# Expert weights: seven units in one row of memory, moved in pairs

## The chip, the cores and the metric

The kernel runs on one core of a Trainium2 chip. The metric is device time in microseconds. Five engines work side by side and meet through semaphores: TensorE (PE; its weight loads are listed as PEld), VectorE (DVE), ScalarE (ACT), GpSimd (POOL) and SyncE (SP). SP issues nearly all transfers from memory (HBM) into the on-chip memory; 16 DMA engines carry them out. Everything here is 32-bit floating point.

## The reference

256 tokens of width 1024 pass through two networks. The first has two layers, each with a mixer of two attentions, a feed-forward part and a gated side input; in its second layer the feed-forward part is a mixture of 8 experts, of which each token uses 2. The second network has two layers of feed-forward, mixer and feed-forward, and a last norm. What the change touches is the mixture:

```python
def _swiglu(x, w1, w3, w2):
    return (jax.nn.silu(x @ w1) * (x @ w3)) @ w2

# _moe: every token goes to its two best experts, in blocks of one expert each
logits = (xt @ w_router).astype(jnp.float32)
top_v, top_e = lax.top_k(logits, TOP_K)          # TOP_K = 2 of 8
gates = jax.nn.softmax(top_v, axis=-1)
...
def run(args):
    xb, e = args
    return _swiglu(xb, w1[e], w3[e], w2[e])      # w1, w3: 1024 x 3584, w2: 3584 x 1024
yb = lax.map(run, (buf.reshape(n_blocks, EXPERT_BLOCK, D), block_e)).reshape(P, D)
y = jnp.zeros((T, D), x.dtype).at[stok].add(yb[dest] * sg[:, None].astype(x.dtype))
```

All 8 experts' weights are read once: 8 x 3 x 1024 x 3584 numbers of 4 bytes, 352 MB, half of what the kernel reads in all.

## The kernel before

The kernel is one straight program per engine, written out by hand in the order in which it runs; the waits stand in it by hand too. All weights pass through one tile, `weight_ring`, of four slots. For ordinary layers SP fills a slot at a time (`load`, L477) when TensorE has counted the slot's old contents as used.

For the experts the same memory is cut finer. An expert's hidden width, 3584, is cut into 28 **units** of 128 columns. A unit holds the pieces of w1, w3 and w2 for those columns, 3072 numbers in each of 128 partitions: 12 KB per partition, 1536 KB in all. Seven units make a **round** and lie in the ring at once (`expert_unit`, L428); four rounds make an expert, and 8 experts follow each other.

*The transfers.* The first round's seven are issued at L521, as ring slots come free from the layer ahead. Behind that, `load_round` (L522) issues unit q of each round when the same unit of the round before has been used: the wait at L525 is for the count `expert_used`. Each unit has a semaphore of its own, `expert_loaded[q]`. SP handles its waits and issues strictly in order. In memory the array `experts` holds one unit behind the other, each a block of 128 rows of 12 KB.

*TensorE.* For each expert `gather` (L806) first collects the up to 80 tokens that chose it, by 64 products with a table of ones and zeros, and ScalarE copies them out (L1461). Then `expert_rounds` (L817) runs over four rounds. In step q it waits for unit q's landing (L822), makes the **up** product of unit q (`chosen_up`, 64 matrix instructions at L838), and then the **down** product of unit q-1 (`chosen_down`, 32 at L848), which counts `expert_used` up by one. Between the two, ScalarE takes the silu of one half (L1451) and VectorE multiplies it with the other (L1877), while TensorE makes the next up product. The last down product of a round follows in a step of its own. After four rounds `expert_result` (L852) turns the sums and scatters them back to the tokens (L868), and the next expert's gather follows. During that border between experts no weight is used, while transfers go on as far as the ring has room.

If some expert had more than 80 tokens, another branch (`whole_up`, `whole_down`) would take all tokens through it; in the profiled execution it does not run.

The steps of the prediction rest on L521 and L526 (issues), L822 (waits for landings), L838 and L848 (the products).

Of the kernel before, what the change touches and what calls it, by code (L numbers as in the profile page):

```python
# [15 lines left out]
P = 128  # L16
# [10 lines left out]
DENSE_FF, EXPERT_FF, EXPERTS = 2816, 3584, 8  # L27
# [28 lines left out]
SLOTS = 4  # L56
# [4 lines left out]
EXPERT_UNIT = 3 * KT * P  # L61
EXPERT_UP = 2 * KT * P
ROUND = 7
EXPERT_UNITS = EXPERT_FF // P
ROUNDS = EXPERT_UNITS // ROUND
MIX1, PLE, MIX2 = 19, 3, 22
DENSE_START = MIX1 + PLE
MOE_START = DENSE_START + FFN_UNITS + MIX1 + PLE
# [144 lines left out]
def build(nc, a, out):  # L213

    with ExitStack() as ctx:
        def sb(name, words, dtype=F32):
            return ctx.enter_context(nc.sbuf_tensor(name, [P, words], dtype))

        ring = sb("weight_ring", SLOTS * UNIT)
# [138 lines left out]
        def new(name):  # L358
            return ctx.enter_context(nc.semaphore(name))

        loaded = [new(f"slot{i}_loaded") for i in range(SLOTS)]
        unit_used = new("unit_used")
# [24 lines left out]
        expert_loaded = [new(f"expert_unit{q}_loaded") for q in range(ROUND)]  # L387
        expert_used = new("expert_unit_used")
# [35 lines left out]
        def whole_unit_bank(which):  # L424

            return 4 if which == DENSE else 6

        def expert_unit(q):  # L428

            at = (2 * (MOE_START % SLOTS) + q) % (2 * SLOTS) * EXPERT_UNIT  # L430
            return ring[:, at:at + EXPERT_UNIT]

        def pair(jobs, name):

# [40 lines left out]
        @block.sync  # L475
        def _(sp):
            def load(c, turns, source, words=GEMM):  # L477

                if not (isinstance(turns, int) and c + SLOTS * turns < SLOTS):
                    sp.wait_ge(unit_used, c - SLOTS + 1 + SLOTS * turns)  # L480
                base = (c % SLOTS) * UNIT
                sp.dma_start(ring[:, base:base + words], source).then_inc(loaded[c % SLOTS], 16)

            def load_ffn(name, n, c0, turns):

                for u in range(FFN_STEPS):
                    load(c0 + u, turns, a[name + "_up"][(n * FFN_STEPS + u) * P:(n * FFN_STEPS + u + 1) * P, :])
                for d in range(DOWN_UNITS):
                    words = 2 * D * min(2, FFN_STEPS - 2 * d)
                    load(c0 + FFN_STEPS + d, turns, a[name + "_down"][(n * DOWN_UNITS + d) * P:(n * DOWN_UNITS + d + 1) * P, 0:words], words)  # L490

            for i in range(KT // 2):
                for place, name, words in ((arena, "xT", 2 * SEQ), (ring, "first_wide", 2 * 512)):
                    last = i == KT // 2 - 1 and name == "first_wide"
                    sp.dma_start(place[:, i * words:(i + 1) * words], a[name][0:P, i * words:(i + 1) * words]).then_inc(loaded[0] if last else x_loaded[i], 16)
            narrow = {1: ("latent1", KT * (LATENT - 512)), 8: ("w_uq", 3 * 768), 9: ("w_ukv", 2 * D), MIX1: ("ple_proj", 2 * D)}
            c = 0
            for l in range(LAYERS):
                wide = 0
                for u in range(MIX1 + PLE):  # L500
                    if c == 0:
                        wide += 1
                    elif u in narrow:
                        name, words = narrow[u]
                        load(c, 0, a[name][l * P:(l + 1) * P, :], words)
                    else:
                        at = l * 18 + (33 - wide if l == 1 and wide >= 16 else wide)
                        load(c, 0, a["first_wide"][at * P:(at + 1) * P, :])
                        wide += 1
                    c += 1  # L510
                    if c == 2:

                        sp.wait_ge(start_loaded, 16 * START_LOADS)
                    if c == SLOTS:
                        sp.dma_start(x_rows[:], a["x_rows"][:, :]).then_inc(start_loaded, 16)
                if l == 0:
                    load_ffn("dense", 0, c, 0)
                    c += FFN_UNITS
            for q in range(ROUND):
                sp.wait_ge(unit_used, MOE_START - SLOTS + 1 + q // 2)  # L520
                sp.dma_start(expert_unit(q), a["experts"][q * P:(q + 1) * P, :]).then_inc(expert_loaded[q], 16)  # L521
            def load_round(e, g):  # L522

                for q in range(ROUND):
                    sp.wait_ge(expert_used, ROUND * (ROUNDS * e + g) + q - ROUND + 1)  # L525
                    sp.dma_start(expert_unit(q), a["experts"][bass.ds((e * EXPERT_UNITS + ROUND * g + q) * P, P), :]).then_inc(expert_loaded[q], 16)  # L526

            with sp.Fori(1, ROUNDS) as g:
                load_round(0, g)
            with sp.Fori(1, EXPERTS) as e:  # L530
                with sp.Fori(0, ROUNDS) as g:
                    load_round(e, g)
            sp.wait_ge(expert_used, EXPERTS * EXPERT_UNITS)
            for l in range(LAYERS):
                turns = l * (LAYER2 // SLOTS)
                load_ffn("ffn1", l, BLOCK2, turns)

                for view_, name in ((wsT, "spatial_w"), (bs, "spatial_b")):
                    sp.dma_start(view_, a[name][bass.ds(l * P, P), :].rearrange("p (g t) -> p g t", g=A_GROUPS)).then_inc(s["params"].sem, 16)
                wide = 0  # L540
                for u in range(MIX2):
                    c = BLOCK2 + FFN_UNITS + u
                    if u == 3:
                        load(c, turns, a["swa_kv"][bass.ds(l * P, P), :], KT * 256)
                    else:
                        load(c, turns, a["second_wide"][bass.ds((l * (MIX2 - 1) + wide) * P, P), :])
                        wide += 1
                load_ffn("ffn2", l, FFN2_START, turns)
            sp.wait_ge(*s["mix"].by(LAYERS - 1))
            sp.dma_start(last_row, a["final_norm"][:, :]).then_inc(once["row_loaded"].sem, 16)  # L550
            for h in range(HALVES):
                sp.wait_ge(*once["g"].by(0, h + 1))
                sp.dma_start(out[h * P:(h + 1) * P, :], xn[:, h]).then_inc(once["stored"].sem, 16)
            sp.wait_ge(*once["stored"].by(0))
# [76 lines left out]
        def _(pe):  # L631
# [185 lines left out]
            def expert_rounds(e, up, down, ready=None):  # L817

                with pe.Fori(0, ROUNDS) as g:
                    for q in range(ROUND + 1):  # L820
                        if q < ROUND:
                            pe.wait_ge(expert_loaded[q], 16 * (ROUNDS * e + g + 1))  # L822
                            if q == 0 and ready is not None:
                                pe.wait_ge(*ready.by(e))
                            up(q).then_inc(moe["hidden"].sem, 1)
                        if q == 1:
                            pe.wait_ge(*route["cleared"].by(e))
                        if q > 0:
                            pe.wait_ge(*moe["gated"].by(e, ROUND * g + q))
                            down(q - 1).then_inc(expert_used, 1)  # L830
# [88 lines left out]
            for l in range(LAYERS):  # L919
# [74 lines left out]
                for name in ("dq0", "dq1", "dk0", "dk1", "dv0", "dv1"):  # L994
# [10 lines left out]
                    if l == 0 and name in ("dq0", "dq1", "dk0", "dk1"):  # L1005
                        i = ("dq0", "dq1", "dk0", "dk1").index(name)
# [45 lines left out]
                for i in range(MAPS1 + 3):  # L1052
                    for n in GATES1[i]:
# [3 lines left out]
                        at = n % 4 * P  # L1057
# [5 lines left out]
                    if i < MAPS1:  # L1063
                        pe.wait_ge(*banks_free(f"scores{i}", l))
                        for m in range(2):
                            if i < PAIRS1:
                                q, k = qT[0:MLA_QK, 2 * i + m, :], kT[0:MLA_QK, 2 * i + m, :]
                            else:
                                q, k = dqT[64 * m:64 * m + 64, i - PAIRS1, :], dkT[64 * m:64 * m + 64, i - PAIRS1, :]
# [348 lines left out]
        def _(act):  # L1418
# [27 lines left out]
            def expert_silus(e, tokens):  # L1446

                with act.Fori(0, ROUNDS) as g:
                    for q in range(ROUND):
# [1137 lines left out]
def tiles(w):  # L2587

    k, n = w.shape
    return w.reshape(k // P, P, n).transpose(1, 0, 2).reshape(P, -1)  # L2590
# [6 lines left out]
def network_units(w1, w3, w2, step=FF_STEP):  # L2597
    out = []
    for i in range(0, w1.shape[1], step):
        out.append(np.concatenate([tiles(w1[:, i:i + step]), tiles(w3[:, i:i + step]), tiles(w2[i:i + step])], axis=1))  # L2600
    return out
# [35 lines left out]
def arrange(i):  # L2637
# [4 lines left out]
    for l in range(LAYERS):  # L2642
# [12 lines left out]
        first_wide=np.concatenate(wide), latent1=np.concatenate(latent1), w_uq=np.concatenate(uq), w_ukv=np.concatenate(ukv),  # L2655
        ple_proj=np.concatenate([tiles(w) for w in i["w_ple_proj"]]),
        dense_up=dense_up, dense_down=dense_down,
        experts=np.concatenate([u for e in range(EXPERTS) for u in network_units(i["expert_w1"][0, e], i["expert_w3"][0, e], i["expert_w2"][0, e], P)]),
        pT=np.concatenate([tiles(np.ascontiguousarray(p[0].T)) for p in i["p"]]),
        ln_mix=np.concatenate([np.concatenate([repeated(i["ln_mix_g"][l]), repeated(i["ln_mix_b"][l])], axis=1) for l in range(LAYERS)]),  # L2660
        ln_ffn=np.concatenate([np.concatenate([repeated(i["ln_ffn_g"][l]), repeated(i["ln_ffn_b"][l])], axis=1) for l in range(LAYERS)]),
# [44 lines left out]
```

## Time and profile before

| | us |
|---|---|
| median of 3 runs (lowest to highest) | 3135.03 (3132.81 to 3135.41) |
| the profiled execution | 3133.49 |
| its span, first to last instruction | 3131.8 |
| TensorE busy in it | 3082.3 (98%) |
| VectorE busy | 1326.7 (42%) |
| ScalarE busy | 445.9 (14%) |

The profile lists one execution. A window's DMA share is the mean busy share of the 16 DMA engines, and GB/s is what they moved; granted clock 1.00 is TensorE's full speed. The chain is found by going back from the last instruction: each piece is followed by what it released. For a transfer the view of DMA issues gives the time from the issue to the landing, the moment at which its semaphore has its full count.

### The profile page before, as it was taken

The page shows a single profiled execution, that of the slowest core. Times are in us where ns is not written, and L with a number is a line of the kernel's source. Part 1 is how long each engine was busy: PE and PEld are TensorE (multiplying, and loading weights), DVE is VectorE, ACT ScalarE, POOL GpSimd, SP SyncE. Part 2 cuts the span into 40 slices and gives each one's busy share as a digit, 9 for nine tenths or more (in the row PEclk, how much of TensorE's full clock was granted, in tenths as well). Part 3 has the DMA queues.
Part 4 walks back from the last instruction along what each step waited for, and adds up shares of the span by engine and source line. Part 5 has one row for each costly group of instructions (what it writes and reads, how often), then busy time and mean ns, then how long its engine had stood idle before and what let it go on. Part 6 is the DMA issues. An engine that isn't in the chain of part 4 may idle for free.

```text
span 3131.8 us, 79620 instructions
## 1 busy us (share of the span) xinstructions
PE 3082.3 (98%) x36280; PEld 2622.5 (84%) x36280; DVE 1326.7 (42%) x2660; ACT 445.9 (14%) x1079; POOL 53.9 (2%) x87
## 2 busy tenths in 40 slices
PE   9999999999999999999998999999999999999998
PEld 6686894978599999999997967898995976999894
DVE  2252566543201110111014665754566565654465
ACT  1250000042111111111111001211100001111100
POOL 0000000000000000000000000000000000000000
PEclk9999999999999999999999999999999999999999
DMA  7434443432699999999996444433444444434442
GB/s 261 143 114 161 162 161 145 186 132 106 251 416 423 426 426 427 426 426 426 427 426 243 176 164 177 151 144 136 175 175 152 179 160 162 176 135 162 151 172 87
DMA packets 63239, 716.24 MB, mean 229 GB/s; under 512 B 7584, under 2 KB 9248, under 8 KB 11904
## 3 DMA queue, kind: packets, MB, share of 16 engines
q1 hardware_dynamic: 59328, 703.62, 57.0%
q0 software_dynamic: 1152, 8.02, 0.7%
q10 hardware_dynamic: 2624, 2.65, 0.4%
q8 instruction: 102, 1.67, 0.2%
q14 instruction: 33, 0.27, 0.0%
HBM read 711.38 MB, written 1.05 MB: 227 GB/s over the span
## 4 chain that ended last, share of the span: by engine, by line
PE 93%; DMA 4%; DVE 2%; ACT 1%; issue 1%; POOL 0%; SPq 0%; POOLq 0%; DVEq 0%; ACTq 0%
PE psum L647 50%; PE psum L838 13%; PE psum L768 10%; PE psum L848 7%; PE psum L904 4%; DMA weight_ring<-in_experts 4%; PE psum L1166 1%; PE psum L868 1%; PE psum L1259 1%; PE psum L813 1%; PE psum L685 1%; PE psum L681 1%; PE psum L975 0%; PE psum L680 0%; POOL statistics L566 0%
## 5 line engine op out<-in xcount | busy, mean ns | idle before, releaser
L647 PE MATMUL psum<-arena,weight_ring 128*128 128x128 f32 (+1 forms) x6752 | 938.6, 299 | 9.0 <-DVE arena L2302 5.3
L647 PEld LDWEIGHTS psum<-arena,weight_ring 128*128 128x128 f32 x6752 | 881.2, 192 | 53.4 <-issue 14.9
L838 PE MATMUL psum<-arena,weight_ring 128*64 128x80 f32 x14336 | 531.3, 233 | 8.8 <-ACT arena L1461 6.3
L838 PEld LDWEIGHTS psum<-arena,weight_ring 128*64 128x64 f32 x14336 | 510.0, 137 | 13.4 <-ACT arena L1461 7.6
L647 PE MATMUL psum<-weight_ring,arena 128*128 128x128 f32 (+4 forms) x3264 | 494.7, 309 | 2.7 <-DVE arena L2071 2.7
L647 PEld LDWEIGHTS psum<-weight_ring,arena 128*128 128x128 f32 x3264 | 431.4, 191 | 55.5 <-issue 34.3
L1877 DVE TENSOR_TENSOR arena<-arena,psum 128x80 f32<-128x80 f32 x224 | 53.4, 238 | 691.0 <-ACT arena L1451 691.0
L848 PE MATMUL psum<-arena,weight_ring 128*64 128x80 f32 x7168 | 281.7, 233 | 2.3 <-issue 2.3
L848 PEld LDWEIGHTS psum<-arena,weight_ring 128*64 128x64 f32 x7168 | 263.0, 137 | 2.7 <-issue 2.7
L1451 ACT ACTIVATE arena<-psum 128x80 f32<-128x80 f32 x224 | 53.4, 238 | 642.8 <-PE psum L838 642.8
L904 PE MATMUL psum<-weight_ring,arena 128*128 128x512 f32 x320 | 138.8, 592 | 0.0
L647 PE MATMUL psum<-arena 128*128 128x128 f32 (+3 forms) x1072 | 135.7, 279 | 0.0
L768 PE MATMUL psum<-weight_ring,arena 128*128 128x512 f32 x270 | 135.5, 592 | 0.0
L1766 DVE TENSOR_TENSOR weight_ring<-weight_ring,psum 128x256 f32<-128x256 f32 x50 | 21.1, 421 | 259.6 <-ACT weight_ring L1438 259.6
L647 PEld LDWEIGHTS psum<-arena 128*128 128x128 f32 (+1 forms) x1072 | 126.3, 185 | 2.1 <-issue 1.0
L768 PE MATMUL psum<-weight_ring 128*128 128x512 f32 x260 | 125.4, 592 | 0.0
L904 PEld LDWEIGHTS psum<-weight_ring,arena 128*128 128x128 f32 x320 | 60.3, 190 | 72.3 <-issue 72.2
L768 PEld LDWEIGHTS psum<-weight_ring 128*128 128x128 f32 x260 | 49.4, 190 | 62.2 <-issue 62.2
L768 PEld LDWEIGHTS psum<-weight_ring,arena 128*128 128x128 f32 x270 | 50.6, 190 | 60.3 <-issue 60.3
L647 PE MATMUL psum<-weight_ring 128*128 128x128 f32 x800 | 97.5, 275 | 0.0
L647 PEld LDWEIGHTS psum<-weight_ring 128*128 128x128 f32 x800 | 93.3, 192 | 0.0
L768 PE MATMUL psum<-arena,weight_ring 128*128 128x512 f32 x180 | 86.2, 592 | 0.0
(292 smaller groups left out, 2367.8 us busy)
## 6 DMA issues: line engine op xcount, KB each, us to landing
weight_ring<-in_experts SPq DMA_DIRECT2D x224, 1536.0 KB, 14.5
weight_ring<-in_ffn_up SPq DMA_DIRECT2D x44, 2048.0 KB, 7.7
weight_ring<-in_second_wide SPq DMA_DIRECT2D x42, 2048.0 KB, 7.8
weight_ring<-in_first_wide SPq DMA_DIRECT2D x35, 2048.0 KB, 8.8
weight_ring<-in_ffn_down SPq DMA_DIRECT2D x20, 2048.0 KB, 7.8
weight_ring<-in_dense_up SPq DMA_DIRECT2D x11, 2048.0 KB, 8.0
weight_ring<-in_dense_down SPq DMA_DIRECT2D x5, 2048.0 KB, 8.0
weight_ring<-in_ffn_down SPq DMA_DIRECT2D x4, 1024.0 KB, 5.2
```

Source lines behind the costliest of these rows:

```text
L647: m = pe.matmul(o, lhs, rhs, start=i == 0, stop=i == len(terms) - 1)
L681: return pe.matmul(o[:, P:MAP], q[:, P:SEQ], k, start=True, stop=True)
L685: m = pe.transpose(o[:, n * P:(n + 1) * P], weights[:, n * P:(n + 1) * P], ident[:])
L768: return pe.matmul(psum[:, bank], lhs, rhs, start=p == 0, stop=p == FFN_STEPS - 1, skip_group_check=True)
L813: mm = pe.matmul(psum[g * STRIP:(g + 1) * STRIP, 6 + k // 4, k % 4 * CAP:(k % 4 + 1) * CAP], X[:, h, at:at + STRIP], slots_hot[:, h, :], s ...
L838: mm = pe.matmul(psum[g * STRIP:(g + 1) * STRIP, q % 4, m * CAP:(m + 1) * CAP], w[:, m, k, g * STRIP:(g + 1) * STRIP], chosen[:, k, :], st ...
L848: mm = pe.matmul(psum[g * STRIP:(g + 1) * STRIP, 4 + k // 4, k % 4 * CAP:(k % 4 + 1) * CAP], w[:, at:at + STRIP], hT[:, q % 4, 0:CAP], sta ...
L868: m = pe.matmul(psum[:, 2 + 2 * h + n], tokens_hot[0:CAP, h, :], expert_rows[0:CAP, n * 512:(n + 1) * 512], start=True, stop=True)
L904: m = pe.matmul(banks(jobs, name)[:, n, :], lhs[:, k, half * P:(half + 1) * P], w[:, k, :], start=k == 0, stop=k == KT - 1, skip_group_che ...
L1166: m = pe.matmul(o, xT[:, k, h * P:(h + 1) * P], w[:, k, :], start=k == 0, stop=k == KT - 1, skip_group_check=True)
L1451: nc.scalar.activation(sil[:, q % 2, 0:tokens], psum[:, q % 4, 0:tokens], ACT.Silu).then_inc(moe["silu"].sem, 1)
L1877: v.tensor_tensor(hT[:, q % 4, 0:tokens], sil[:, q % 2, 0:tokens], psum[:, q % 4, apart:apart + tokens], ALU.mult).then_inc(moe["gated"].s ...
```

## The change

A round's seven units are put into one row of memory: for each of the 128 partitions, 7 x 12 KB = 84 KB lie side by side. They are moved by four transfers in the place of seven: units 0 and 1, units 2 and 3, units 4 and 5 (24 KB per partition, 3072 KB each), and unit 6 alone. SP issues a pair when both of its units of the round before have been used, so it waits for the count of the second. TensorE waits for a pair's landing ahead of its first unit and no longer ahead of its second. Ring, products, their order and the number of bytes are the same.

```diff
+EXPERT_LOADS = ((0, 1), (2, 3), (4, 5), (6, 6))
...
+        def expert_units(first, last):
+
+            at = (2 * (MOE_START % SLOTS) + first) % (2 * SLOTS) * EXPERT_UNIT
+            return ring[:, at:at + (last + 1 - first) * EXPERT_UNIT]
+
         def expert_unit(q):
 
-            at = (2 * (MOE_START % SLOTS) + q) % (2 * SLOTS) * EXPERT_UNIT
-            return ring[:, at:at + EXPERT_UNIT]
+            return expert_units(q, q)
...
-            for q in range(ROUND):
-                sp.wait_ge(unit_used, MOE_START - SLOTS + 1 + q // 2)
-                sp.dma_start(expert_unit(q), a["experts"][q * P:(q + 1) * P, :]).then_inc(expert_loaded[q], 16)
+            for first, last in EXPERT_LOADS:
+                sp.wait_ge(unit_used, MOE_START - SLOTS + 1 + last // 2)
+                sp.dma_start(expert_units(first, last), a["experts"][0:P, first * EXPERT_UNIT:(last + 1) * EXPERT_UNIT]).then_inc(expert_loaded[first], 16)
+
             def load_round(e, g):
 
-                for q in range(ROUND):
-                    sp.wait_ge(expert_used, ROUND * (ROUNDS * e + g) + q - ROUND + 1)
-                    sp.dma_start(expert_unit(q), a["experts"][bass.ds((e * EXPERT_UNITS + ROUND * g + q) * P, P), :]).then_inc(expert_loaded[q], 16)
+                for first, last in EXPERT_LOADS:
+                    sp.wait_ge(expert_used, ROUND * (ROUNDS * e + g) + last - ROUND + 1)
+                    sp.dma_start(expert_units(first, last), a["experts"][bass.ds((e * ROUNDS + g) * P, P), first * EXPERT_UNIT:(last + 1) * EXPERT_UNIT]).then_inc(
+                        expert_loaded[first], 16)
...
                         if q < ROUND:
-                            pe.wait_ge(expert_loaded[q], 16 * (ROUNDS * e + g + 1))
+                            for first, last in EXPERT_LOADS:
+                                if q == first:
+                                    pe.wait_ge(expert_loaded[first], 16 * (ROUNDS * e + g + 1))
...
-        experts=np.concatenate([u for e in range(EXPERTS) for u in network_units(i["expert_w1"][0, e], i["expert_w3"][0, e], i["expert_w2"][0, e], P)]),
+        experts=np.concatenate([np.concatenate(units[g:g + ROUND], axis=1) for units in (
+            network_units(i["expert_w1"][0, e], i["expert_w3"][0, e], i["expert_w2"][0, e], P) for e in range(EXPERTS)) for g in range(0, EXPERT_UNITS, ROUND)]),
```

SP's program in the loop over the rounds of experts 1 to 7, before (128x3072 is one unit, 128x6144 a pair; the count waited for is a register's, computed by the rows between):

```order
57 L526 ISA [waits expert_unit_used]
58 L526 DMA weight_ring<-in_experts 128x3072
59 L525 REGISTER_ALU
60 L526 ISA [waits expert_unit_used]
61 L526 DMA weight_ring<-in_experts 128x3072
62 L525 REGISTER_ALU
63 L526 ISA [waits expert_unit_used]
64 L526 DMA weight_ring<-in_experts 128x3072
```

and the same place now:

```order
49 L532 ISA [waits expert_unit_used]
50 L532 DMA weight_ring<-in_experts 128x6144
51 L531 REGISTER_ALU
52 L532 ISA [waits expert_unit_used]
53 L532 DMA weight_ring<-in_experts 128x6144
54 L531 REGISTER_ALU
55 L532 ISA [waits expert_unit_used]
56 L532 DMA weight_ring<-in_experts 128x6144
57 L532 ISA [waits expert_unit_used]
58 L532 DMA weight_ring<-in_experts 128x3072
```

Where seven waits with an issue each stood, four stand, and each of the first three issues moves two units behind one wait.

TensorE's program at the start of a round, before (L838 is an up product, L848 a down product):

```order
623 L824 REGISTER_ALU [waits expert_unit0_loaded]
624 L838 MATMUL psum<-arena,weight_ring 64x80 [waits route_columns]
625 L838 MATMUL psum<-arena,weight_ring 64x80 x31
626 L838 MATMUL psum<-arena,weight_ring 64x80 [waits expert_unit1_loaded]
627 L838 MATMUL psum<-arena,weight_ring 64x80 x31
628 L829 ISA [waits route_cleared]
629 L848 MATMUL psum<-arena,weight_ring 64x80 [waits expert_gated]
630 L848 MATMUL psum<-arena,weight_ring 64x80 x15
631 L838 MATMUL psum<-arena,weight_ring 64x80 [waits expert_unit2_loaded]
632 L838 MATMUL psum<-arena,weight_ring 64x80 x31
```

and now (L847 and L857 are the same two products):

```order
623 L833 REGISTER_ALU [waits expert_unit0_loaded]
624 L847 MATMUL psum<-arena,weight_ring 64x80 [waits route_columns]
625 L847 MATMUL psum<-arena,weight_ring 64x80 x63
626 L838 ISA [waits route_cleared]
627 L857 MATMUL psum<-arena,weight_ring 64x80 [waits expert_gated]
628 L857 MATMUL psum<-arena,weight_ring 64x80 x15
629 L847 MATMUL psum<-arena,weight_ring 64x80 [waits expert_unit2_loaded]
630 L847 MATMUL psum<-arena,weight_ring 64x80 x31
```

The wait for unit 1's landing is gone, and with it those for units 3 and 5 further on; units 0 and 1 start behind one wait, for their common landing. The products stand in the same order.

## Rows read from the trace of the kernel before

**Rows 1.** The page: busy time, then DMA share and rate in 40 equal slices.

```profile
PE 3082.3 (98%) x36280; PEld 2622.5 (84%) x36280; DVE 1326.7 (42%) x2660; ACT 445.9 (14%) x1079; POOL 53.9 (2%) x87
...
DMA  7434443432699999999996444433444444434442
GB/s 261 143 114 161 162 161 145 186 132 106 251 416 423 426 426 427 426 426 426 427 426 243 176 164 177 151 144 136 175 175 152 179 160 162 176 135 162 151 172 87
```

**Rows 2.** Busy time, clock, DMA share and rate of four stretches; columns in line one.

```profile
core 0: us, PE busy (x) PEld busy (x) DVE busy (x) ACT busy (x) POOL busy (x), PEclk, DMA share, GB/s
18.00:34.00 16.00, 16.00 (x79) 13.01 (x78) 4.47 (x21) 6.37 (x15) 1.76 (x4) 1.00 1.01 428
860.00:900.00 40.00, 37.56 (x1072) 37.08 (x1070) 2.62 (x11) 5.06 (x13) 0.00 (x0) 1.00 1.00 409
1000.00:1600.00 600.00, 590.38 (x16114) 570.04 (x16112) 70.36 (x223) 87.54 (x211) 0.00 (x0) 1.00 1.01 426
1672.00:1688.00 16.00, 9.82 (x29) 4.39 (x27) 10.60 (x16) 4.17 (x8) 2.58 (x5) 1.00 1.02 432
```

**Rows 3.** The chain in order of time, expert stage: start us, us, what.

```profile
955.92 4.65 PE psum L838 x128
...
1057.98 4.65 PE psum L838 x128
...
1263.76 4.65 PE psum L838 x128
...
1333.94 19.70 DMA weight_ring<-in_experts
...
1367.09 4.65 PE psum L838 x128
...
1573.69 4.65 PE psum L838 x128
...
1663.56 2.43 PE psum L838 x64
```

**Rows 4.** PE timeline, 1230 to 1360: start us, us, engine, line, operation, count.

```profile
1250.35 2.44 PE L838 MATMUL psum<-arena,weight_ring 128*64 128x80 f32 x64
...
1269.35 2.38 PE L838 MATMUL psum<-arena,weight_ring 128*64 128x80 f32 x64
1271.56 1.28 PE L848 MATMUL psum<-arena,weight_ring 128*64 128x80 f32 x32
1272.66 2.38 PE L838 MATMUL psum<-arena,weight_ring 128*64 128x80 f32 x64
...
1342.60 2.44 PE L838 MATMUL psum<-arena,weight_ring 128*64 128x80 f32 x64
...
1353.68 2.43 PE L838 MATMUL psum<-arena,weight_ring 128*64 128x80 f32 x64 [0.15 <-DMA weight_ring<-in_experts]
```

**Rows 5.** SP timeline, five issues of expert transfers: start us, us, line, transfer.

```profile
856.72 0.35 SPq L526 DMA_DIRECT2D weight_ring<-in_experts  x1
...
860.04 0.34 SPq L526 DMA_DIRECT2D weight_ring<-in_experts  x1
...
924.09 0.33 SPq L526 DMA_DIRECT2D weight_ring<-in_experts  x1
...
1269.80 0.33 SPq L526 DMA_DIRECT2D weight_ring<-in_experts  x1
...
1273.03 0.33 SPq L526 DMA_DIRECT2D weight_ring<-in_experts  x1
```

**Rows 6.** DMA issues, first, third, fourth of these, then all ffn_up: us to landing.

```profile
weight_ring<-in_experts SPq DMA_DIRECT2D x1, 1536.0 KB, 6.2
...
weight_ring<-in_experts SPq DMA_DIRECT2D x1, 1536.0 KB, 15.3
...
weight_ring<-in_experts SPq DMA_DIRECT2D x1, 1536.0 KB, 10.0
...
weight_ring<-in_ffn_up SPq DMA_DIRECT2D x44, 2048.0 KB, 7.7
```

## The prediction

> **What bounds the kernel now.** I read the page's slices first: TensorE is busy 98% of the span, and in slices 11 to 21 (some 820 to 1650 us) the DMA engines are at nine tenths or more with 426 GB/s; elsewhere they are about half idle [rows 1]. The change touches only that stretch, the experts, so the question is which of two nearly full resources decides there. The windows give 1.01 of DMA share over 1000 to 1600 us, with TensorE busy for 590.38 of 600 us at the full clock [rows 2].
>
> The chain in order of time settles it. The piece "L838 x128" is the first up product of an expert, so the distance of two such pieces is the time of one expert. From expert 1 to expert 2 it is 1057.98 - 955.92 = 102.06 us; from expert 4 to 5 it is 1367.09 - 1263.76 = 103.33 us, and there the chain ends in a transfer: issued at 1333.94, 19.70 us long, TensorE starting 0.04 us behind it at 1353.68 [rows 3, 4]. A unit is 12 KB in 128 rows, 1.573 MB; at 426 GB/s that is 3.69 us, and the up products that wait for landings start (1353.68 - 1342.60) / 3 = 3.69 us apart [rows 4]. 28 units x 3.69 = 103.3 us. So TensorE needs 102.06 us for an expert and the transfers 103.3: the transfers bound the stage by a little over 1%, and the 7 units of buffer just keep the DMA queue filled across an expert's border, where TensorE spends some 10 us on other work. How nearly they do so: the first issue behind the border, at 1269.80, lands 10.0 us later, while an issue into an empty queue, at 856.72, lands after 6.2 [rows 5, 6]. So the queue still held 3.8 us of work at that point.
>
> **What the change does, part by part.** Write the units of a round as 01, 23, 45 (pairs) and 6.
>
> Fewer, longer rows: 128 transfers for 224, and 24 KB rows for 12 KB. The trace has no 24 KB row. The nearest rows are stretches that move 16 KB rows with a full queue: 428 GB/s over 18 to 34 us, 432 over 1672 to 1688 (a window's edges count whole packets, so these scatter), beside 426 for 12 KB [rows 2]. If a row costs a fixed amount beside its bytes, going from 12 to 24 KB saves twice what 12 to 16 KB does: (428 - 426) / 426 x 2 = 0.94% of a pair's 7.38 us, 0.07 us; the 432 gives 0.21 us; the bounds are 0.21 saved and, since the differences are within the scatter, 0.1 us lost. I take 0.07, from the longer-lived saturated stretch that agrees with the full share.
>
> The Trainium skill, "DMA: Bandwidth & Descriptors" (Bandwidth, and Anatomy of one DMA) advises large batches because each DMA pays a fixed part of about 2 us; by that figure alone 96 transfers fewer would give back an estimated 192 us. The trace differs for a filled queue, where 3.69 us lie between landings and no 2 us besides [rows 4]; the fixed part shows only on an empty one.
>
> Coarser waiting, which the trace lets me price. Two things shift against the queue at the border.
> - SP issues pair 01 when unit 1 is used, not unit 0: at 1273.03 in the place of 1269.80, 3.23 us later [rows 5].
> - In the last round of an expert, where TensorE waits for landings, it now waits for 45 together and then does 4, 5 and 6 at its own pace, 3.32 us each (1275.98 would follow 1272.66, which follows 1269.35 by 3.31 [rows 4]). It reaches unit 6 at 6.64 us behind the landing of 45, whereas unit 6 itself lands 3.69 us behind it: 2.95 us later than now.
> Together 6.2 us, against the 3.8 us that the queue held. The queue runs dry for about 2.4 us at every border. That is the term that nothing hides: the stage is transfer bound, so each dry microsecond is a microsecond of the span.
>
> The same as a closed cycle, from one expert's 45 of the last round to the next one's:
> - TensorE's leg, landing of 45 to the issue of the next expert's second 01: 0.04 + 6.64, then unit 6's up product to that issue as in the trace, 1250.35 to 1273.03 = 22.68 [rows 4, 5]; 29.36 us. Inside it lie the expert's result, the gather, three up products and two down products (the second from 1271.56 on), all unchanged.
> - A start on an empty queue: 6.2 - 3.69 = 2.5 us; the ffn_up transfers, 2.097 MB, give 7.7 - 4.92 = 2.8 [rows 6]. I take 2.6; 2.5 and 2.8 are the bounds.
> - From there 9 pairs and 2 single units land back to back: 20 x 3.69 = 73.8, less 9 x 0.07: 73.2.
> Sum 105.1 us, against 103.33. It exceeds TensorE's own 102.06, so the cycle is consistent: TensorE waits about 3.0 us per expert, at units 2 and 4 of the last two rounds.
>
> Expert 0 is the same leg begun by its first reuse of the ring: 01 is issued at 860.04 instead of 856.72 [rows 5]. Before, the 20 units behind the first took until 924.09 + 15.3 = 939.39, from 856.72 + 6.2 = 862.92: 76.5 instead of 73.8, so 2.7 us are lost there to other things, which the 409 GB/s of 860 to 900 also shows [rows 2, 5, 6]; I keep them. 860.04 + 2.6 + 73.2 + 2.7 = 938.5, then 0.04 + 6.64 and 13.41 from unit 6 to the next expert (1250.35 to 1263.76 [rows 3, 4]): expert 1 starts at 958.6, 2.7 us late.
>
> Sum: six cycles bring expert 7 to 958.6 + 630.8 = 1589.4 (1573.69 now), and its last unit 6 lies 105.1 - 13.4 = 91.7 us on, at 1681.1, against 1663.56 [rows 3]: 17.5 us later. Everything behind hangs on that unit through TensorE, which is the chain there too, and the next stage's first load waits for the same count, so nothing gives it back. The start of the stage has cover: the first round's transfers wait for the same slots as before and are needed only behind the gather; unit 0 landing with unit 1 costs nothing there, and if that cover were gone it would cost one unit, 3.69 us. SP's issues cost a third of a microsecond each, and SP waits anyway. The profiled execution took 3133.49 us (span 3131.8); with 17.5 it is 3151.0, and against the median 3135.03, 1.5 us above it, 3152.5 us.
>
> **Rivals.**
> - Faster, because longer rows and fewer transfers raise the rate. For it: the transfers do bound the stage. It needs 9 x saving to exceed the 2.4 us of dry queue, 0.27 us per pair, beyond even the 432 GB/s row; and TensorE's own pace caps the gain: 955.92 + 6 x 102.06 brings expert 7 to 1568.28, 5.4 us earlier, and 1.2 more come in expert 7 itself. About 3129 us. A version of the same: only the first of the two shifts counts (3.2 < 3.8), the queue stays filled, and 12 x 0.07 x 7.5 = 6 us are gained. Against: the second shift follows from the order of TensorE's waits.
> - No change: the empty queue costs less than its 2.5 us, since it empties only just before the next issue. At 0.7 us the cycle would be 103.2, which is today's; 3131 to 3141 us. Against: both empty starts of the trace pay it in full.
> - Slower by far: rows now lie 84 KB apart, and reading pieces of such rows could be slower than reading 1.5 MB in one run. Its place is the 73.2 us leg; it decides from about 1% on. At the 4% by which the 409 GB/s stretch falls short [rows 2], the leg grows by 2.9 us, eight times: 17.5 + 24 = some 42 us, 3177 us; at 2% 3164. Against: nothing in the trace reads worse for its layout.
> [...]
>
> **How the numbers follow.** The forecast 0.71, faster 0.07, no change 0.09, far slower 0.13. About the forecast: no saving per pair adds 9 x 0.07 x 8 = 5 us, 0.1 lost adds 12; 0.21 saved takes 10; a start of 2.8 adds 1.6, 2.5 takes 0.8; without the 2.7 us of expert 0 it is 2.7 less. Its own range is 3143 to 3164. The range for 8 in 10 is 3143 to 3167: it drops the faster and unchanged cases and the far end of the third rival. A difference that a measurement of this kernel can tell from none is 0.2%, 6.3 us: faster 0.07, same 0.09, slower 0.84.
>
> **What would show it.** In the profile after: experts 105 us apart in the chain, from expert 1 on already; DMA share over 1000 to 1600 us at about 0.98 and the rate near 419 GB/s (28 x 1.573 MB / 105.1); the first issue behind each border landing about 9.9 us after it, that is at once (2.6 + 7.3); TensorE waiting on transfers about 1.7 us at unit 2 and 0.7 at unit 4 in an expert's last round, and hardly at unit 6. If experts are 102 to 103 us apart and the DMA share stays at 1.01, the dry queue is wrong. If the share stays full while experts are over 106 us apart, the layout slows the transfers.

## The result, and the profile after

| | before | after |
|---|---|---|
| median of 4 runs, us (lowest to highest) | 3134.59 (3132.81 to 3135.41) | 3163.65 (3161.26 to 3164.79) |
| ratio, with its 95% interval | | 1.0091 (1.0078 to 1.0104) |
| span of the profiled execution | 3131.8 | 3162.9 |
| first up product of expert 0 to the last of expert 7 | 850.76 to 1663.56: 812.8 | 853.96 to 1693.24: 839.3 |

The change makes the kernel slower by 29.1 us, where 17.5 were forecast. The expert stage alone grew by 26.5 us. The rest of the span's 31.1 us is 3.2 us by which the stage began later and 1.4 in what follows it.

The page after, with the lines that answer to [rows 1]:

```profile
PE 3089.5 (98%) x36280; PEld 2624.7 (83%) x36280; DVE 1326.1 (42%) x2660; ACT 445.4 (14%) x1079; POOL 53.6 (2%) x87
...
DMA  7434443433699999999996444434444444534442
GB/s 255 144 113 160 160 169 146 175 133 111 251 415 406 409 417 421 408 410 428 414 409 269 172 168 160 175 134 160 160 160 168 165 171 156 188 120 163 154 177 87
```

TensorE is busy for only 7.2 us more, and the rate in the slices of the experts falls from 426 GB/s to between 406 and 428. Busy time of the engines in stretches of the kernel after, to be read against [rows 2], then four single microseconds behind one border:

```profile
860.00:900.00 40.00, 36.98 (x1054) 36.50 (x1052) 2.61 (x11) 3.89 (x12) 0.00 (x0) 1.00 0.88 359
1000.00:1600.00 600.00, 572.48 (x15548) 550.83 (x15544) 68.83 (x217) 83.22 (x203) 0.00 (x0) 1.00 0.98 417
...
1077.00:1078.00 1.00, 1.00 (x35) 1.00 (x32) 0.24 (x1) 0.15 (x1) 0.00 (x0) 1.00 0.06 25
1078.00:1079.00 1.00, 1.00 (x36) 1.00 (x34) 0.00 (x0) 0.00 (x0) 0.00 (x0) 1.00 0.00 0
...
1087.00:1088.00 1.00, 1.00 (x36) 1.00 (x34) 0.24 (x1) 0.11 (x1) 0.00 (x0) 1.00 0.72 221
1088.00:1089.00 1.00, 1.00 (x35) 1.00 (x32) 0.00 (x0) 0.00 (x0) 0.00 (x0) 1.00 0.85 319
```

The share over 600 us is 0.98, down from 1.01. The two lines with 0.06 and 0.00 are the hole that the prediction spoke of: hardly a packet starts between 1077 and 1079 us, and SP issues the next pair only at 1078.16, in the middle of it. The two lines ten microseconds on show a second, shallower dip that it did not speak of.

The chain of the kernel after in order of time, to be read against [rows 3]:

```profile
1068.90 4.65 PE psum L847 x128
...
1175.13 4.65 PE psum L847 x128
...
1281.55 4.65 PE psum L847 x128
...
1387.85 4.65 PE psum L847 x128
...
1600.15 4.65 PE psum L847 x128
...
1671.31 15.20 DMA weight_ring<-in_experts
```

Experts are now 106.2 to 106.4 us apart here (106.23, 106.42, 106.30; the next one, not shown, 105.92), not 103.33 and not the 105.1 of the forecast. SP's first three issues behind the border ahead of expert 2, from its timeline (start us, us, line, transfer):

```profile
1078.16 0.33 SPq L532 DMA_DIRECT2D weight_ring<-in_experts  x1
...
1084.79 0.33 SPq L532 DMA_DIRECT2D weight_ring<-in_experts  x1
...
1091.43 0.33 SPq L532 DMA_DIRECT2D weight_ring<-in_experts  x1
```

and their landings, from the view of DMA issues (the last number: us from the issue to the landing), to be read against [rows 6]:

```profile
weight_ring<-in_experts SPq DMA_DIRECT2D x1, 3072.0 KB, 9.8
...
weight_ring<-in_experts SPq DMA_DIRECT2D x1, 3072.0 KB, 11.7
...
weight_ring<-in_experts SPq DMA_DIRECT2D x1, 3072.0 KB, 12.4
```

Issue and landing time added give landings at 1088.0, 1096.5 and 1103.8. The first is the forecast to a tenth: 2.6 for the empty start and 7.3 for the pair. The third lies 7.3 behind the second, the pace of a filled queue. But the second lies 8.5 behind the first, though it was issued 3.2 us before the first had landed. The first two landings behind the seven borders, those ahead of experts 1 to 7, are 8.2 to 8.9 us apart: 0.9 to 1.6 us too many each time. The second dip in the windows lies just there: between 1087 and 1089 us, around the first landing at 1088.0 and 2 to 4 us behind the second issue at 1084.79, the DMA engines have too little to do. They run short before the landing is counted, so the time to the landing is more than the work that they still hold.

TensorE's waits for landings in that expert's last two rounds (PE timeline; in brackets the idle time before):

```profile
1122.17 2.43 PE L847 MATMUL psum<-arena,weight_ring 128*64 128x80 f32 x64 [0.98 <-DMA weight_ring<-in_experts]
...
1129.48 2.44 PE L847 MATMUL psum<-arena,weight_ring 128*64 128x80 f32 x64 [0.45 <-DMA weight_ring<-in_experts]
...
1147.77 2.43 PE L847 MATMUL psum<-arena,weight_ring 128*64 128x80 f32 x64 [1.44 <-DMA weight_ring<-in_experts]
...
1155.08 2.43 PE L847 MATMUL psum<-arena,weight_ring 128*64 128x80 f32 x64 [0.45 <-DMA weight_ring<-in_experts]
```

They stand at units 2 and 4 of both rounds, as forecast, 3.3 us an expert.

### The profile page after: what moved, and what is told of

Same layout as the page of the kernel before. It is cut to its first block, busy times and chain, and to the rows that moved or that the text cites. A ratio compares the mean times of both kernels' runs of the same rounds, so it can differ in the third digit from the quotient of the medians.

```text
span 3162.9 us, 79245 instructions
## 1 busy us (share of the span) xinstructions
PE 3089.5 (98%) x36280; PEld 2624.7 (83%) x36280; DVE 1326.1 (42%) x2660; ACT 445.4 (14%) x1079; POOL 53.6 (2%) x87
## 4 chain that ended last, share of the span: by engine, by line
PE 89%; DMA 8%; DVE 1%; ACT 1%; issue 1%; POOL 0%; SPq 0%; POOLq 0%; DVEq 0%; ACTq 0%
PE psum L654 50%; PE psum L847 11%; PE psum L775 10%; DMA weight_ring<-in_experts 8%; PE psum L857 6%; PE psum L913 4%; PE psum L1175 1%; PE psum L877 1%; PE psum L1268 1%; PE psum L820 1%; PE psum L692 1%; PE psum L688 1%; PE psum L984 1%; PE psum L687 0%; PE psum L1242 0%
## 5 line engine op out<-in xcount | busy, mean ns | idle before, releaser
L847 PE MATMUL psum<-arena,weight_ring 128*64 128x80 f32 x14336 | 531.5, 233 | 32.2 <-DMA weight_ring<-in_experts 25.8
L847 PEld LDWEIGHTS psum<-arena,weight_ring 128*64 128x64 f32 x14336 | 509.5, 137 | 38.7 <-DMA weight_ring<-in_experts 30.8
L857 PE MATMUL psum<-arena,weight_ring 128*64 128x80 f32 x7168 | 281.5, 233 | 2.9 <-issue 2.9
L857 PEld LDWEIGHTS psum<-arena,weight_ring 128*64 128x64 f32 x7168 | 262.8, 137 | 3.2 <-issue 3.2
## 6 DMA issues: line engine op xcount, KB each, us to landing
weight_ring<-in_experts SPq DMA_DIRECT2D x32, 1536.0 KB, 17.5
```

The lines of the kernel that those rows point to most:

```text
L847: mm = pe.matmul(psum[g * STRIP:(g + 1) * STRIP, q % 4, m * CAP:(m + 1) * CAP], w[:, m, k, g * STRIP:(g + 1) * STRIP], chosen[:, k, :], st ...
L857: mm = pe.matmul(psum[g * STRIP:(g + 1) * STRIP, 4 + k // 4, k % 4 * CAP:(k % 4 + 1) * CAP], w[:, at:at + STRIP], hT[:, q % 4, 0:CAP], sta ...
```

## The experiments

The prediction's own arithmetic (reserve 3.8 us against two shifts, a start on an empty queue 2.6 us, nothing more for the transfer behind it) is the **first form** in what was expected. **N** is the theory that the profile after suggested: an issue that comes too shortly before the landing ahead of it costs something even though the queue is not empty, and the less of that **lead** it has, the more. Further rivals are named where they stand. Ratios are to the kernel before on the same chip.

### The layout alone

`layout_singles` is the kernel after with rows of 84 KB in memory, but seven transfers of one unit:

```diff
-EXPERT_LOADS = ((0, 1), (2, 3), (4, 5), (6, 6))
+EXPERT_LOADS = tuple((q, q) for q in range(ROUND))
```

> The rows of 84 KB stay, but each unit is moved and waited for alone, as before the change. Theory W (the coarser waiting starves the transfers): the layout costs nothing, experts 103.3 us apart, transfers 3.69 us, the time that of before, 3134.6 us within 5. Rival L (reading 12 or 24 KB pieces of rows 84 KB apart is slower, above all when transfers start anew): much of the 29 us stays, 3150 us or more, with landings more than 3.69 us apart.

Measured: 3134.87 us, ratio 1.0002 (0.9992 to 1.0011). Its window of the same stretch reads as before:

```profile
1000.00:1600.00 600.00, 590.65 (x16134) 570.71 (x16130) 70.18 (x223) 87.32 (x211) 0.00 (x0) 1.00 1.01 426
```

The pitch of 84 KB costs nothing for pieces of 12 KB, and the section without the border shows pairs of 24 KB at full rate. The rival "slower by far", by slower rows, falls.

### The two waits, together and one by one

These three take the kernel before, its layout and its seven transfers, and coarsen only the waits: SP's, TensorE's, or both.

```diff
# sp_waits, both_waits
-sp.wait_ge(expert_used, ROUND * (ROUNDS * e + g) + q - ROUND + 1)
+sp.wait_ge(expert_used, ROUND * (ROUNDS * e + g) + min(q | 1, ROUND - 1) - ROUND + 1)
# pe_waits, both_waits
-pe.wait_ge(expert_loaded[q], 16 * (ROUNDS * e + g + 1))
+if q % 2 == 0:
+    for landing in range(q, min(q + 2, ROUND)):
+        pe.wait_ge(expert_loaded[landing], 16 * (ROUNDS * e + g + 1))
```

> Memory, rows and the seven transfers of before; only the waiting is that of the pairs: SP issues units 0 and 1 when 1 is used, and so on, and TensorE waits for both landings of a pair. Rival L: the time of before, 3134.6 us. Theory W in the form of the prediction (only an empty queue costs, 2.6 us at each border): without the longer rows' 0.07 us a pair, experts 105.7 us apart, the stage 20 us longer than before, 3155 us. Theory W in a second form, N (a transfer that is issued with less than about 5 us of work ahead of it is late too: 2.6 us at a lead of 0, 1.3 at 2.6, nothing at 5): experts 106.8 us apart, the stage 30 us longer, 3164 us.

> Before, with only SP's coarser waits (units 0 and 1 issued when 1 is used, and so on); TensorE waits for each unit alone. The first form of theory W: 3.23 us later against 3.8 us in the queue, no empty queue at the borders, experts 103.3 us apart from expert 3 on, the stage 1.5 us longer, 3136 us. Second form N: the queue gets near to empty and that costs 1.2 us a border, experts 104.5 us apart, the stage 10.6 us longer, 3145 us.

> Before, with only TensorE's coarser waits (both landings of a pair ahead of its first up product); SP issues each unit when it is free. First form: 2.95 us later against 3.8 us in the queue, experts 103.3 us apart from expert 3 on, the stage 1 us longer, 3136 us. Second form N: experts 104.4 us apart, the stage 9.7 us longer, 3144 us.

Measured: both 3165.9 us, ratio 1.0094 (1.0077 to 1.0110); SP's alone 3143.17, 1.0026 (1.0016 to 1.0036); TensorE's alone 3140.25, 1.0017 (1.0007 to 1.0027). So the whole loss comes from the waits: with them and with the short transfers of before, the kernel is 31.4 us slower, as much as with the change. And they do not add up: alone they cost 8.7 and 5.8 us, together over twice the sum, since either one alone still leaves some of the reserve. With TensorE's alone experts are 103.3 us apart at most borders, as before; with SP's alone they are 103.8 to 104.3 apart.

The chain of both_waits, experts 107.2 us apart:

```profile
1176.34 4.65 PE psum L840 x128
...
1283.50 4.65 PE psum L840 x128
```

What a short lead costs can be read from issues and landings behind the border ahead of expert 3. In pe_waits the first issue had 3.30 us of lead (issue 1169.33, landing ahead of it 1172.64) and landed 3.69 us behind it: no cost. In sp_waits it had 3.00 (1173.84, 1176.84) and landed 4.37 behind: 0.7 us. In both_waits it came 0.04 us after the landing ahead of it (1185.70, 1185.66) and landed 6.33 behind: 2.6 us, and the third transfer there, with 3.40 us of lead, 4.88 behind the one ahead: 1.2 us. One border is not a curve, though: at all seven borders of sp_waits the first issue had 3.0 us of lead, and it cost between nothing and 0.9 us. N in the form "the lead alone decides" falls too, since 3.3 us cost nothing in a queue that had stayed full (0.4 at one border of pe_waits) and 3.4 us cost 1.2 just after one that had run dry. The first form falls by both_waits, which was 11 us slower than it said. What holds is: a start on an empty queue costs 2.4 to 2.9 us, and the next transfer, which comes with only some 3 us of lead, costs about 1 us more (0.9 to 1.6 at all seven borders of the change, 1.2 to 1.4 at six of the seven of both_waits; at the one where it cost nothing, the lead was 3.7 and the expert 1 us shorter). Why a lead of 3.3 us is enough in a full queue and not behind an empty start, no row here shows.

### Only the first issue behind the border early

`first_pair_split` is the kernel after with units 0 and 1 moved singly again, so that the first issue behind a border comes as early as before:

```diff
-EXPERT_LOADS = ((0, 1), (2, 3), (4, 5), (6, 6))
+EXPERT_LOADS = ((0, 0), (1, 1), (2, 3), (4, 5), (6, 6))
```

> The change with the first pair split: units 0, 1, 23, 45, 6, so the first issue behind a border is not delayed; pair 23 then is the first that waits for its second unit. First form: the queue runs dry by 1.9 us at pair 23, experts 104.6 us apart, the stage 12 us longer than before, 3146 us. Second form N: short leads at 0, 1 and 23, experts 105.5 to 106.0 us apart, the stage 19 to 23 us longer, 3154 to 3158 us. If only the first issue behind the border mattered, the loss would be gone: 3131 us.

Measured: 3157.34 us, ratio 1.0077 (1.0061 to 1.0092), within the range that N gave and far from the others, though N's reason does not hold as it stands. Behind the border ahead of expert 2 units 0 and 1 now had 3.3 and 3.7 us of lead and landed 3.7 and 4.3 us behind the transfer ahead. The pair 23 then had only 1.3 us (issued 1078.14, unit 1 landing 1079.46) and landed 9.1 us behind it instead of 7.3. The late issue has only moved on by one transfer: every transfer behind the border must come in time, not the first alone.

### Three units in a transfer

```diff
-EXPERT_LOADS = ((0, 1), (2, 3), (4, 5), (6, 6))
+EXPERT_LOADS = ((0, 2), (3, 5), (6, 6))
```

> A larger dose: units 012, 345, 6, rows of 36 KB. Either form of theory W has the queue dry in every round and not only at the border, since six of seven units wait for the third of their transfer: experts 117 (first form) to 119 us (N) apart, the stage 110 to 130 us longer, 3245 to 3265 us. If the loss went with the number of merged transfers alone it would be some 40 us, 3175 us.

Measured: 3277.63 us in one run, 143 above before, more than expected. Experts are 119 to 122 us apart. A part that no theory had was TensorE's clock. The stretch of 600 us, and two parts of it, up to and behind one stall:

```profile
1000.00:1600.00 600.00, 530.39 (x13826) 510.81 (x13822) 59.53 (x190) 73.75 (x180) 0.00 (x0) 0.96 0.88 365
...
1140.00:1149.40 9.40, 6.67 (x194) 6.52 (x192) 0.48 (x2) 1.76 (x3) 0.00 (x0) 1.00 1.02 431
1149.50:1152.70 3.20, 3.20 (x53) 3.20 (x51) 0.24 (x1) 0.24 (x1) 0.00 (x0) 0.50 0.89 380
```

TensorE waited 2.73 us for a landing before 1148.22, was busy for 6.67 of 9.40 us there, and then worked at a granted clock of 0.50, the level of 1.2 GHz, while it was busy throughout. Thirteen such stretches of 3.4 us lie in the 600 us, which makes the mean of 0.96. They follow waits of this length often but not each time (a wait of 2.46 us before 1026.99 has none behind it), so that the waits bring this second price is likely, not shown.

### Without the border

If the border's length against the reserve is the cause (theory **W**), a shorter border must give the loss back. In both kernels the gather takes only the first 128 tokens and the scatter products are 64 columns wide instead of 512; this leaves out part of the computation. All transfers and waits stay.

```diff
-                    for h in range(HALVES):
+                    for h in range(1):
...
-                                           slots_hot[:, h, :], start=h == 0, stop=h == HALVES - 1)
+                                           slots_hot[:, h, :], start=True, stop=True)
...
-                        m = pe.matmul(psum[:, 2 + 2 * h + n], tokens_hot[0:CAP, h, :], expert_rows[0:CAP, n * 512:(n + 1) * 512], start=True, stop=True)
+                        m = pe.matmul(psum[:, 2 + 2 * h + n, 0:64], tokens_hot[0:CAP, h, :], expert_rows[0:CAP, n * 512:n * 512 + 64], start=True, stop=True)
```

> The change, with work left out at the border between experts: the gather takes the first 128 tokens only, and the scatter's eight products have 64 columns in the place of 512 (so the experts' result is not the reference's). That shortens TensorE's leg by some 4.4 us and leaves transfers and waits as they are. Theory W: the leg closes the cycle, so the issue behind the border comes 4.4 us earlier against the queue; experts 102.5 us apart (first form, and N if the lead reaches 4.4 us) to 103.2 us (N, if less is saved); 3132 to 3140 us, some 25 to 30 us less than the change. If the pairs lose for another reason than lookahead at the border, experts stay some 106 us apart, 3163 us.

> The same work left out of the kernel before (its experts' result is not the reference's either). There the transfers bound the cycle and the queue stays filled, so 4.4 us less of TensorE's work at each border bring next to nothing: experts 103.3 us apart from expert 1 on, only expert 1 to 3 start earlier, the stage 2 us shorter, 3133 us. If TensorE's border lies on the chain there too, 8 x 4.4 us would come off, 3100 us.

Measured: the kernel after with the short border 3135.26 us, ratio to before 1.0005 (0.9995 to 1.0014); the kernel before with it 3135.96, 0.9999 (0.9990 to 1.0009). The same cut takes 28.4 us from the changed kernel and nothing from the one before. Chain and window of the changed kernel with it:

```profile
1261.38 4.65 PE psum L847 x128
...
1363.77 4.65 PE psum L847 x128
```

```profile
1000.00:1600.00 600.00, 573.46 (x15976) 563.66 (x15974) 69.70 (x223) 86.05 (x210) 0.00 (x0) 1.00 1.00 429
```

and of the kernel before with it:

```profile
1260.06 4.65 PE psum L838 x128
...
1363.39 4.65 PE psum L838 x128
```

```profile
1000.00:1600.00 600.00, 580.16 (x15894) 563.37 (x15892) 69.68 (x223) 86.05 (x210) 0.00 (x0) 1.00 1.01 426
```

With the queue filled at every border (the first issue there has 3.4 us of lead and costs nothing) pairs are the quicker transfer: an expert in 102.4 us here (up to 102.9 where the second landing is some 0.5 late) against 103.3, at 429 GB/s against 426. This is the saving of the longer rows: 0.9 us an expert at best, and 12 pairs at the 0.07 of the forecast are 0.84. The whole stage is no shorter for it (813.1 us against 812.6), since the first expert takes 103.9 us with pairs and 100.5 with single units. W holds: the border's length against the reserve is the cause.

### A ring of eight units

To give pairs their reserve back, two programs let rounds of eight units run on across experts, with the ring's eighth place filled, once in pairs and once singly. `ring8_pairs` and `ring8_singles` write the rounds out for two experts, so TensorE's inner loop holds 8 units and the outer one 24 and two borders; `ring8_if_pairs` and `ring8_if_singles` keep one short loop and put the border under a condition in it. The core of the edit:

```diff
-with sp.Fori(1, EXPERTS) as e:
-    with sp.Fori(0, ROUNDS) as g:
-        load_round(e, g)
+with sp.Fori(1, RING_ROUNDS) as r:
+    for first, last in EXPERT_LOADS:
+        sp.wait_ge(expert_used, RING * r + last - RING + 1)
```

and, of TensorE's program in the two with a condition (WAVE is 4 units, RING 8, turns 7 for two experts):

```diff
+with pe.Fori(0, turns) as r:
+    expert_wave(2 * ee, 2 * (turns * ee + r), range(WAVE), turns * ee + r, up, down, ready)
+    with pe.If(r == turns // 2):
+        border(2 * ee)
+    expert_wave(2 * ee, 2 * (turns * ee + r) + 1, range(WAVE, RING), turns * ee + r, up, down, ready)
```

> The pairs with one unit more of room: all 8 units of the ring are used, in rounds of 8 (four pairs) that run on across the experts, so every issue comes one unit, 3.69 us of transfer, earlier in its queue. Transfers, rows and waits are pairs as in the change. If pairs as such are slow (rival L or any fixed price of a pair), the time stays near 3163 us. Theory W, lookahead: nearly all of the 29 us come back. First form (only an empty queue costs): experts 102.5 us apart, 3130 us. Second form N (a short lead costs too; by the leads measured so far 2.6 us at none, some 0.7 at 3, nothing from 4.5 on): experts 103.1 to 103.6 us apart, 3135 to 3138 us.

> The same ring of 8 with single units (12 KB rows in memory rows of 96 KB). The control for the new loops: transfers bound the steady experts as before, 103.3 us apart, and the longer ring spares the thin queue of expert 0: the stage some 4 us shorter than before, 3131 us. If the longer loops cost TensorE something, it shows here as experts over 103.3 us apart.

> All 8 units of the ring again, with a shorter program: two experts are one loop of 7 ring rounds, and the border stands once in it, under a condition, so 8 units and two borders stand in TensorE's code instead of 24 units and two borders. Single units; the control. If the code length was what cost 75 us, experts lie 103.3 to 104.5 us apart (the wait for the cleared sums stands ahead of the up product at every second border, 1 us each) and the time is 3131 to 3140 us. If the longer ring itself costs, it stays near 3209 us.

> The same program with four pairs a ring round. Theory W, lookahead: with one unit more of room the pairs lose at most a little against the single units of the same program: first form -3 to 0 us, second form N 0 to 5 us. Any price of pairs or long rows as such, or a loss that more room does not cure: the 25 to 29 us between the two remain.

Measured: 3209.66 us, ratio 1.0241 (1.0225 to 1.0257), and 3209.33, 1.0240 (1.0226 to 1.0254), for the written-out pairs and singles; 3578.16, 1.1417 (1.1395 to 1.1440), and 3609.62, 1.1509 (1.1490 to 1.1528), with the condition. The expectations missed, for a reason that has nothing to do with the ring. TensorE's waits over 1000 to 1600 us (line, for what, us in total, times, longest; "issue" is time in which the engine waited for nothing that the profile shows) in ring8_singles:

```profile
PE psum L847 <- issue: 23.6, 20, 1.9
PE psum L812 <- issue: 9.8, 3, 3.4
PE psum L857 <- issue: 8.3, 7, 2.8
```

and in ring8_if_singles, with its window of the same stretch:

```profile
PE psum L846 <- issue: 149.9, 52, 6.3
...
1000.00:1600.00 600.00, 435.03 (x10061) 413.91 (x10058) 45.11 (x141) 69.24 (x143) 0.00 (x0) 0.85 0.70 274
```

The queue that brings instructions over 850 to 1650 us (packets, MB, share), in the kernel before, then in ring8_singles, then in ring8_if_singles:

```profile
q8 instruction: 6, 0.10, 0.0%
```

```profile
q8 instruction: 75, 1.23, 0.6%
```

```profile
q8 instruction: 154, 2.52, 1.2%
```

TensorE waited for its own program: that is read from the two views together, the idle time with no other cause and the added instruction packets. In ring8_if_singles it also worked at a granted clock of 0.85 on average, so not all of its 476 us are such waits. So these runs do not tell what a ring of eight would give with code as short as now. They say only that pairs cost nothing against singles where the transfers are not the bound (the same time in the first program, 31 us less in the second). No kernel that was run and computes all of it beats the one before.

## Why the prediction was right in its sign and short in its size

The mechanism was right. One term was put at nothing that measured about 1 us an expert.

- *The transfers bound the stage, and the border empties the queue.* Right: the hole at 1077 to 1079 us, and 28.4 us back with a short border.
- *Two shifts, 3.23 and 2.95, against a reserve of 3.8.* Right in the main: both together do not fit (31.4 us), and the issue at 1078.16 came 0.1 us after the transfer ahead had landed, so the first landing came when the sum said. Either alone fits by the sum and should have cost 1 to 1.5 us; measured were 8.7 and 5.8, so the reserve is no sharp edge.
- *0.07 us saved per pair.* Right: pairs land 7.30 us apart in a filled queue, against 2 x 3.69. The 2 us per transfer beside it are, in the Trainium skill, "DMA: Bandwidth & Descriptors" (Anatomy of one DMA), a fit for transfers that GpSimd issues; SP issues these, and no such saving showed.
- *A start on an empty queue, 2.6.* Right for the transfer itself: 2.4 to 2.6. **The term that failed is the next one in the closed cycle**, "From there 9 pairs and 2 single units land back to back", 73.2 us: the second of those pairs is late by 0.9 to 1.6 us, where the prediction had nothing. Six cycles, from 962.66 to 1600.15, took 637.5 us where 6 x 105.13 = 630.8 were forecast: 6.7 us. Expert 0 took 108.7 (853.96 to 962.66) where 107.8 were forecast (850.76 to 958.6), and the last expert 93.1 (1600.15 to 1693.24) where 91.7 were: 0.9 and 1.4. Together 9.0, which is 26.5 less 17.5.
- *"2.7 us are lost there to other things".* This was the warning, in the trace before. The empty start of expert 0 at 856.72 was the only one with reuse of the ring, and behind it the landings were 5.0 and 4.2 us apart instead of 3.69: issues at 856.72, 860.04 and 863.35 landed after 6.2, 7.9 and 8.8 us, at 862.9, 867.9 and 872.1. That is 1.8 of the 2.7 us, in the two transfers behind the start; the other 0.9 lie at the fourth behind it, issued at 872.04. The prediction booked it as a mishap of expert 0, kept it once, and did not ask whether each new empty start would bring it again.
- *TensorE waits at units 2 and 4.* Right in place, 3.3 us an expert instead of 3.0, though shared out otherwise (0.98 and 0.45 in the third round, 1.44 and 0.45 in the fourth).
- *The rivals.* Faster: the rate of pairs is 429 GB/s with a full queue, but the queue does not stay full. No change: an empty start costs its 2.6 us in full. Far slower: right about the time (3164 at 2%) by coincidence, wrong about the cause, since the layout costs nothing.
- The 3.2 us by which the stage began later are, by the traces, not of the change. They arise at two places ahead of the experts where TensorE worked at about half its pace for longer: 1.6 us at the start of the kernel, where nine products took 7.10 us and before 13 took 7.39, and 1.6 around 830 us. The same stretch there, before and after:

```profile
828.00:840.00 12.00, 12.00 (x49) 7.07 (x48) 3.27 (x22) 1.83 (x3) 0.00 (x0) 0.86 1.01 427
...
828.00:840.00 12.00, 12.00 (x45) 7.56 (x44) 3.26 (x22) 1.49 (x2) 0.00 (x0) 0.72 1.01 429
```

The granted clock is 0.72 instead of 0.86 over these 12 us. Three more kernels with pairs or triples began the stage at 849.63 to 850.76, and both_waits, which has the layout of before, at 853.44, so it goes with the execution and not with pairs.

## What to carry to other kernels

Merging two transfers doubles the grain on both sides: the issue waits for the later use, and the consumer for the later landing. Where a queue's reserve is small, count how many us it still holds at the first issue behind the consumer's pause (here 6.3 us from that issue to the landing ahead of it, less the 2.5 that an empty start takes), and set both shifts against it; here longer rows saved 0.07 us a pair, and the emptied queue cost 2.6 us at each border and about 1 us more behind it. And when a residual in the trace is called "other things", ask what state came before it, and whether the change makes that state recur.

## What the runs showed of the hardware that was not expected

- Behind a start on an empty queue the next transfer is late as well: landings 8.2 to 8.9 us apart instead of 7.30 for pairs (leads of 3.0 to 3.3 us), 4.9 to 5.1 instead of 3.69 for single units at six of seven borders (3.2 to 3.6 us).
- The length of a loop has a price. With 24 units in the outer loop's body TensorE's instructions came from memory again: 75 packets in 800 us instead of 6, and 75 us on the kernel. With a condition in a short loop there were 154, and 476 us, a part of it from the lower clock. The Trainium skill, "Runtime: NRT & Kernel Launch" (Instruction fetch mechanics), gives TensorE room for 2048 instructions and says that a branch to what is not held must wait for a fetch. 24 units of 96 products, each a weight load and a matrix instruction, are an estimated 4608, and the 7 units of the loop of before 1344, which agrees with the first pair of programs; that a condition costs still more agrees in kind.
- In the triples a wait of 2.73 us was followed by 3.4 us at a granted clock of 0.50, where waits of up to 1.45 us in the expert stage of the kernel after left it at 1.00.
